# Projecting the memory between the steps of a causal attention, and deferring a norm

### Which function is being tuned?

```python
diff_out = _differential_attention(q_d, k_d, v_d, ...)
mla_out = _rms_norm(_latent_attention(q_m, k_m, v_m), mla_out_g[l])      # 8 heads, causal
x = x + jnp.concatenate([diff_out, mla_out], axis=-1) @ w_out[l]

# _memory_cross_attention(h = rms_norm(x, norm_cross_g), mem_n = rms_norm(mem, norm_mem_g))
q = (h @ w_q).reshape(b, s, MEM_HEADS, MEM_HEAD_DIM)                     # 4 heads of 128
kv = (mem_n @ w_kv).reshape(b, n_mem, 2, MEM_HEADS, MEM_HEAD_DIM)
sc = jnp.einsum('bshd,bmhd->bhsm', q, kv[:, :, 0]) * MEM_HEAD_DIM ** -0.5
o = jnp.einsum('bhsm,bmhd->bshd', softmax(sc), kv[:, :, 1])
x = x + o @ w_o
```

### What does the change do?

The 8 tiles of "memkv" go ahead of "out", and the gaps of the latent attention from the fifth on are placed in the middle of these tiles and after them. The latent attention's scores keep only the second pair of banks. The norm of the memory moves into the second to fourth gap of the latent attention, with its sums in a bank of the linear layers. The norm "cross" becomes a deferred one (the class is in the kernel already): its input is split with the gain alone, tile by tile as "out" adds to x, and the root goes into the copies of "memq" out of PSUM. Several tiles get other places, so the first loads of expert weights wait for other events.

```diff
-          ("ukv", MLA_HEADS, 1, P, S), ("out", KT, KT, P, S),
-          ("memkv", 8, KT, P, NMEM), ("memq", 4, KT, P, S), ("memo", KT, 4, P, S),
+          ("ukv", MLA_HEADS, 1, P, S), ("memkv", 8, KT, P, NMEM),
+          ("out", KT, KT, P, S), ("memq", 4, KT, P, S), ("memo", KT, 4, P, S),
...
             def pe_scores(self, pe, n):
-                before = m - (len(self.banks) if n >= len(self.banks) else 2)
+                before = m - (len(self.banks) if n >= len(self.banks) or self.after else 2)
...
-        for k in range(len(mla.groups)):
-            mla.number(k)
-            mla.beside[k] = []
+        mla.banks = pairs[1:]
...
-        for k, stages in enumerate(at_group):
-            mla.beside[k + 1] += stages
-        fl += [mla, n_mo.part(3), n_mo.root(), n_mo.spread()]
-        n_cross = Norm("cross", KT, S, x_tile, lambda k: vec("norm_cross", k), h_tile, hi, lo,
-                       lambda e: wait_stage_evac(e, "out"),
-                       wait_dst=lambda e: (wait_products(e, "out")), early=True)
...
+        n_mem.sq = n_mem.total = AF[:, 0:4, :].rearrange("p k s -> p (k s)")
+        n_mem.bank = ps_lin[(BASE["memkv"] + 1) % BANKS]
+        mem_squares, mem_root, mem_out = n_mem.steps()
+        MEM_FROM = 4
+        mla_gaps = [[mla.gap(n)] + (at_group[n - 3] if 0 <= n - 3 < len(at_group) else [])
+                    for n in range(len(mla.groups) + 3)]
+        mla_gaps[1].append(mem_squares)
+        mla_gaps[2].append(On(tensor=lambda pe: wait_stage_evac(pe, "ukv")))
+        mla_gaps[2].append(mem_root)
+        mla_gaps[3].append(mem_out)
+        fl += [stage for here in mla_gaps[:MEM_FROM] for stage in here]
+        mem_beside, mem_middle = defaultdict(list), defaultdict(list)
+        for n, here in enumerate(mla_gaps[MEM_FROM:]):
+            (mem_beside if n % 2 else mem_middle)[n // 2] += here
+        fl.append(Linear("memkv", lambda k: mh[:, k, :], lambda k: ml[:, k, :], n_mem.ready, taker(mem_at),
+                         beside=mem_beside, middle=mem_middle))
...
+        fl += [On(tensor=handed_over), n_mo.part(3), n_mo.root(), n_mo.spread()]
+        n_cross = Deferred("cross", lambda k: vec("norm_cross", k), hi_q, lo_q, lambda e, k: wait_evac(e, BASE["out"] + k))
...
         fl.append(Linear("out", out_hi, out_lo, lambda k: s_diff.ready(k) if k < 4 else n_mo.ready(k - 4),
-                         *add_and_square(n_cross), beside=in_steps(n_mem, 0, 2, 4)))
-        fl.append(Linear("memkv", lambda k: mh[:, k, :], lambda k: ml[:, k, :], n_mem.ready,
-                         taker(lambda j: mk[:, j, :]), beside=in_steps(n_cross, 0, 0, 1)))
-        fl.append(Linear("memq", hi, lo, n_cross.ready, taker(lambda j: g(4 + j))))
+                         n_cross.take_act, n_cross.take_dve))
+        fl.append(n_cross.rest())
+        fl.append(Linear("memq", hi_q, lo_q, n_cross.ready, None, scaled(lambda j: g(q_at[j])), opening=n_cross))
...
         def wait_place(sp, r, extras=None):
-                first = {0: lambda: wait_products(sp, "memkv"), 2: lambda: need(sp, *n_cross.ready(KT - 1)),
-                         3: lambda: wait_products(sp, "memq"), 5: lambda: need(sp, *cross.last),
+                first = {0: lambda: wait_products(sp, "memq"), 1: lambda: need(sp, "turn_act", mem_v.t0 + 1),
+                         2: lambda: wait_stage_evac(sp, "memq"), 5: lambda: need(sp, *cross.last),
```

More of the change, by code:

```diff
@@ L398, in __init__ @@
                 self.total = H[:, 6, :] if early else self.sq
-                self.columns, self.at = width // P, 0
+                self.columns, self.at, self.bank = width // P, 0, ps_m
                 self.sq_tile = lambda k: self.sq[:, k * width:(k + 1) * width]
@@ L458, in scalar_root @@
                 need(act, "norm_pe", (self.name, "sum"))
-                done(act.activation(ROOTS[:, self.at:self.at + self.columns], ps_m[:, self.at:self.at + self.columns], ACT.Sqrt,
+                done(act.activation(ROOTS[:, self.at:self.at + self.columns], self.bank[:, self.at:self.at + self.columns], ACT.Sqrt,
                                     bias=col(C_EPS), scale=self.scale), "norm_act", (self.name, "root"))
@@ L500, in vector_out @@
                     done(dve.scalar_tensor_tensor(out=self.dst(k), in0=self.src(k), scalar=self.gain(k),
-                                                  in1=ps_m[:, 0:w], op0=ALU.mult, op1=ALU.mult),
+                                                  in1=self.bank[:, 0:w], op0=ALU.mult, op1=ALU.mult),
                          "norm_dve", (self.name, "h", k))
@@ L520, in tensor_sum @@
                 load_waits(pe, "const")
-                claim(pe)
+                if self.bank is ps_m:
+                    claim(pe)
                 if self.kt > 1:
@@ L526, in tensor_sum @@
                 for i in range(self.columns):
-                    last = pe.matmul(ps_m[:, self.at + i:self.at + i + 1], self.total[:, i * P:(i + 1) * P], ones_col,
+                    last = pe.matmul(self.bank[:, self.at + i:self.at + i + 1], self.total[:, i * P:(i + 1) * P], ones_col,
                                      start=True, stop=True)
@@ L536, in tensor_spread @@
                 for i in range(self.columns):
-                    last = pe.matmul(ps_m[:, i * P:(i + 1) * P], ROOTS[:, self.at + i:self.at + i + 1].to_broadcast([P, P]),
+                    last = pe.matmul(self.bank[:, i * P:(i + 1) * P], ROOTS[:, self.at + i:self.at + i + 1].to_broadcast([P, P]),
                                      ident, start=True, stop=True)
                 done(last, "norm_pe", (self.name, "spread"))
-                held.append(held_by or ("norm_dve", (self.name, "h", self.kt - 1)))
+                if self.bank is ps_m:
+                    held.append(held_by or ("norm_dve", (self.name, "h", self.kt - 1)))
             def tensor(self, pe):
@@ L1495, in program @@
                         causal_pv(lambda h, j: G[:, 12 + j, h * 64:(h + 1) * 64]), lambda o: h_tile(4 + o),
-                        lambda e: (need(e, "mla_act", "keys"), need(e, "rope_dve", ("mla_q", MLA_HEADS))),
-                        lambda e: None, BASE["out"],
+                        lambda e, c: (need(e, "mla_act", "keys"), need(e, "rope_dve", ("mla_q", MLA_HEADS))),
+                        lambda e: None, None,
                         wait_out=lambda e: need(e, "att_pe", ("values", diff.h0 + DIFF_HEADS - 1)),
                         outs=(ps_o,), after=diff, lazy=True)
-        for k in range(len(mla.groups)):
-            mla.number(k)
-            mla.beside[k] = []
+        mla.banks = pairs[1:]
         def diff_gain(dve, k, s, label):
@@ L1567, in program @@
         head_norm = DiffNorm()
-        out_hi = lambda k: AR[:, k if k < 4 else 4 + k, :]
+        out_hi = lambda k: GR[:, 8 + k, :] if k < 4 else AR[:, 4 + k, :]
         out_lo = lambda k: AR[:, (4, 5, 18, 19)[k] if k < 4 else 8 + k, :]
@@ L1574, in program @@
         n_mo.wait_tile = lambda e, k: need(e, "att_act", ("out", mla.o0 + k))
-        n_mo.sq_tile = lambda k: g((2, 3, 6, 7)[k])
+        n_mo.sq_tile = lambda k: (g(2), g(3), SC[:, 0, :], SC[:, 1, :])[k]
         n_mo.total = g(2)
@@ L1603, in program @@
[L1603 to L1606, removed]
+            [head_norm.finish(1), head_norm.spread(2)],
+            [head_norm.finish(2), head_norm.spread(3)],
+            [head_norm.finish(3), square(2)],
+            [high(0), high(1), added(2)],
+            [low(0), low(1), high(2), high(3)],
@@ L1607, in program @@
+            [low(2), low(3)]]
+        memv = lambda f: f.rearrange("p k (a s) -> p (k a) s", a=2)
+        raw1, mh, ml = memv(G[:, 20:24, :]), memv(AR[:, 0:4, :]), memv(GR[:, 20:24, :])
         n_mem = Norm("mem", KT, NMEM, lambda k: raw1[:, k, :], lambda k: vec("norm_mem", k),
                      lambda k: raw1[:, k, :], lambda k: mh[:, k, :], lambda k: ml[:, k, :],
-                     lambda e: (load_waits(e, "mem"), last_head(mla)(e)))
-        n_mem.sq = n_mem.total = H[:, 0:4, :].rearrange("p k s -> p (k s)")
@@ L1611, in program @@
-        n_mem.wait_src = lambda e: (load_waits(e, "mem"), need(e, *n_mo.ready(3)), need(e, *s_diff.ready(3)))
-        mk = memv(8)
+                     lambda e: load_waits(e, "mem"))
+        n_mem.sq = n_mem.total = AF[:, 0:4, :].rearrange("p k s -> p (k s)")
+        n_mem.bank = ps_lin[(BASE["memkv"] + 1) % BANKS]
+        mem_squares, mem_root, mem_out = n_mem.steps()
+        mem_k, mem_v_rows = memv(G[:, 6:8, :]), memv(AF[:, 20:22, :])
+        mem_at = lambda j: mem_k[:, j, :] if j < 4 else mem_v_rows[:, j - 4, :]
@@ new lines, in program, with handed_over @@
+        for n, here in enumerate(mla_gaps[MEM_FROM:]):
+            (mem_beside if n % 2 else mem_middle)[n // 2] += here
+        fl.append(Linear("memkv", lambda k: mh[:, k, :], lambda k: ml[:, k, :], n_mem.ready, taker(mem_at),
+                         beside=mem_beside, middle=mem_middle))
+        def handed_over(pe):
+            held.append(mla.last)
```

(19 more changed lines are left out.)

### What did one profiled run look like?

One profiled execution on the slowest core, in us unless ns is written; L12 is line 12 of the kernel. 1 busy time (PEld: TensorE's weight loads), 2 busy tenths in 40 slices (PEclk: granted clock), 3 DMA queues, 4 the chain that ended last, 5 costly groups with the idle time before them and its releaser, 6 DMA issues.

```text
span 2022.2 us, 27340 instructions
## 1 busy us (share of the span) xinstructions
PE 1881.0 (93%) x10882; PEld 1447.1 (72%) x10882; DVE 1056.4 (52%) x2003; ACT 759.7 (38%) x1606; POOL 123.1 (6%) x108
## 2 busy tenths in 40 slices
PE   6999888998997859999879999999999999999997
PEld 5665567786554437778777888888876688888886
DVE  6757656353211157775655444644567654444444
ACT  4455744441111146523443322322345542222222
POOL 0000000001212135010210000000000000000000
PEclk9999988999999969999999999999999999999998
DMA  5101213349999942122002233232321132323321
GB/s 192 43 10 31 89 45 110 141 149 400 410 410 408 402 173 74 61 66 74 2 1 85 90 103 94 86 112 89 99 73 43 32 105 94 104 92 95 95 94 42
DMA packets 72621, 248.58 MB, mean 123 GB/s; under 512 B 9218, under 2 KB 11522, under 8 KB 71600
## 3 DMA queue, kind: packets, MB, share of 16 engines
q1 hardware_dynamic: 67088, 235.65, 33.2%
q0 software_dynamic: 5408, 11.19, 1.6%
HBM read 242.62 MB, written 12.59 MB: 126 GB/s over the span
## 4 chain that ended last, share of the span: by engine, by line
PE 74%; DVE 7%; DMA 4%; ACT 3%; issue 1%; POOL 0%; DVEq 0%; POOLq 0%; SPq 0%; ACTq 0%
PE ps_pair L299 18%; PE ps_pair L300 18%; PE ps_pair L301 18%; PE ps_pair L2050 5%; DMA w_places<-w_experts 2%; PE ps_turn L2661 2%; PE ps_pair L892 1%; PE ps_out L2061 1%; PE ps_shared L2061 1%; DMA split_acts_as_f<-w_experts 1%; PE ps_out L923 1%; PE ps_pair L2653 1%; DVE g L2461 1%; PE ps_turn L904 1%; DMA g<-rows_h,g_as_int 1%
## 5 line engine op out<-in xcount | busy, mean ns | idle before, releaser
L299 PE MATMUL ps_pair<-split_acts,w_high 128*128 128x512 f32 (+1 forms) x1816 | 722.5, 398 | 25.0 <-DVE split_acts L626 13.2
L301 PE MATMUL ps_pair<-split_acts,w_low 128*128 128x512 f32 (+1 forms) x1816 | 706.0, 389 | 0.0
L300 PE MATMUL ps_pair<-split_acts,w_high 128*128 128x512 f32 (+1 forms) x1800 | 699.8, 389 | 0.0
L299 PEld LDWEIGHTS ps_pair<-split_acts,w_high 128*128 128x128 f32 x1816 | 344.5, 190 | 106.9 <-issue 27.2
L242 DVE TENSOR_TENSOR w_low<-w_raw,w_high 128x1024 fp32r<-128x1024 f32 (+4 forms) x249 | 281.6, 1131 | 258.2 <-ACT w_high L236 256.3
L301 PEld LDWEIGHTS ps_pair<-split_acts,w_low 128*128 128x128 f32 x1816 | 344.0, 189 | 72.2
L300 PEld LDWEIGHTS ps_pair<-split_acts,w_high 128*128 128x128 f32 x1800 | 342.3, 190 | 67.7 <-issue 1.9
L236 ACT ACTIVATE w_high<-w_raw 128x1024 fp32r<-128x1024 f32 (+4 forms) x249 | 242.8, 975 | 145.5 <-PE ps_pair L301 143.2
L372 DVE TENSOR_TENSOR x<-x,ps_pair 128x512 f32<-128x512 f32 x80 | 55.0, 687 | 140.6 <-PE ps_pair L301 140.6
L2288 DVE TENSOR_TENSOR g<-g,ps_pair 64x256 f32<-64x256 f32 x31 | 13.2, 425 | 177.1 <-ACT g L2232 177.1
L3254 ACT ACTIVATE split_acts<-h 128x512 fp32r<-128x512 f32 x44 | 27.9, 633 | 200.1 <-DVE h L3267 200.1
(11 more groups left out here) (562 smaller groups left out, 2392.9 us busy)
## 6 DMA issues: line engine op xcount, KB each, us to landing
w_raw<-w_gu SPq DMA_DIRECT2D x88, 512.0 KB, 3.5
split_acts_as_f<-w_experts SPq DMA_DIRECT2D x42, 1024.0 KB, 19.4
w_places<-w_experts SPq DMA_DIRECT2D x35, 1024.0 KB, 20.3
w_raw<-w_down SPq DMA_DIRECT2D x32, 448.0 KB, 3.2
w_raw<-w_gdnin SPq DMA_DIRECT2D x26, 512.0 KB, 3.6
w_raw<-w_out SPq DMA_DIRECT2D x24, 512.0 KB, 3.6
x<-w_experts SPq DMA_DIRECT2D x12, 1024.0 KB, 20.2
w_raw<-w_down SPq DMA_DIRECT2D x16, 512.0 KB, 3.5
```

Of the source, the lines that this page charges most:

```text
L299: pe.matmul(out, wh[:, k, :], self.high(k), start=(n == 0), stop=False)
L300: pe.matmul(out, wh[:, k, :], self.low(k), start=False, stop=False)
L301: last = pe.matmul(out, wl[:, k, :], self.high(k), start=False, stop=(n == self.kt - 1))
```

### How long did it take before?

| | |
|---|---|
| time, median of 3 runs | 2022.97 us (2021.37 to 2024.8) |
| profiled execution: time / span | 2024.49 us / 2022.2 us |
| TensorE matmul busy | 1881.0 us (93%) |
| VectorE busy | 1056.4 us (52%) |
| ScalarE busy | 759.7 us (38%) |
| TensorE's share of the chain that ended last | 74% |

### What was predicted before the run?

TensorE was taken to set the pace, except in the attention's tail and the memkv stretch. Terms -39 - 2 + 23 - 5 - 2 + 6 + 6 = -13 us took 2022.97 to about 2010 us, range 1998 to 2021.

### Faster or slower?

Run time stayed within half a per cent, up by 0.46%.

The changed kernel takes 2032.48 us (median of 7 runs, 2031.71 to 2036.8) against 2022.97 us of the kernel before (7 runs beside them, 2020.87 to 2026.84). The ratio is 1.0046, 95% interval 1.0035 to 1.0056: slower by about 9 us. The profiled spans are 2031.3 and 2022.2 us.

A forecast was written before the change was run, and what follows sets the result against it.

The forecast's parts named there:

- The forecast for this part of the kernel: From the latent attention to the query projection: savings and new costs sum to -13 us, which later stages should keep.
- 6 us on the opening: Start of the latent attention: the memory norm, its table loads and 16 VectorE operations move there, adding 6 us.
- Removing the query norm's queue from between the two projections: Between output and query projection: nearly all of a 40.5 us stretch goes, 1 us left for the last tile, saving 39 us.
- 2 us more for a better clock: Start of the output projection: about 2 us of low clock goes, its length otherwise kept.
- The stretch of 40.5 us that was read as memkv: Between output and query projection: said to hold memkv, 32.67 us busy at clock 0.87, with a 6.37 us TensorE wait.
- 0.4 us on each of 15 gaps: Latent attention: with one pair of banks every group waits for the last one's exponentials, adding 6 us.
- Filling 5 us of the idle tail: Latent attention's tail: about 5 us of memkv's matmuls fill its 6.4 us of idle time.
- 2 us of clock there: Latent attention's tail: a better clock gives some 2 us.
- 23 us for memkv's own matmuls: Inside the latent attention: 8 memkv tiles, 2.88 us each undisturbed, add 23 us.
- The way to the other side: Latent attention: serial score chain through ScalarE and VectorE, each gap over 1.5 us dearer, ending near 2032 us; slower 0.08.

### Why was the prediction wrong?

The main cause: the move of the memory projection (memkv) into the latent attention put 21.0 us of new cost there, where break-even allowed 12.5 (the 35.5 us that the later stages lost, less the 23.0 us of the projection's own matmuls). About half, 9.9 us, is the norm of the memory, whose work on ScalarE and VectorE now stands in the attention's chain: with the norm left out the kernel took 2024.89 us, as much as the kernel before it on that chip (2025.01 us). The other half, 11.1 us, is what stayed when the norm was gone. It is put down to the scores' single pair of PSUM banks and to the order of the gaps: the kernel before with these two alone took 2050.58 us, 25 us more, and its opening (from the first scores to those of the fifth group) was longer by the same 7.1 us that were left over in the opening here. With both pairs given back and the order kept it took 2037.17 us, and 5.8 of the opening's 7.1 us were gone. That the same holds inside the interleaved kernel is inferred; no run gave the pair back there.

The forecast for this part of the kernel was 13 us gained, and 8.4 us were lost. The 21.4 us between them are, term by term:

- 6 us on the opening, to which the memory's norm moves: this is the step that failed. The opening cost 16.4 us beside the half tile of memkv that runs in it. With the norm out it was still 7.1 us too long, so 9.4 us go with the norm and 7.1 us with the chain of scores and exponentials. The forecast named these causes but had no term for the clock there. TensorE's idle time with the norm out was only 1.2 us more than before; the rest of the 7.1 us is the granted clock, which stayed at 0.50 in the whole opening where the kernel before had 0.79.
- Removing the query norm's queue from between the two projections, 39 us and 2 us more for a better clock: right in kind, and 35.5 us in size. With the query norm deferred and nothing moved the kernel was faster by 8.9 us in its medians (2016.11 against 2025.01 us), and in the changed kernel TensorE stood idle for 0.03 us of the 68.92 us from the output projection to the transposes. The stretch of 40.5 us that was read as memkv held the end of one projection and the start of the next (memkv's first matmul started at 322.64 us, that of the query projection at 358.57, so 35.9 us), and the output projection still began at the low clock, its first matmul 0.77 us in both traces.
- 0.4 us on each of 15 gaps, 6 us: the gaps after the opening cost 8.9 us. There, too, scores waited for exponentials, 4.6 us in all.
- Filling 5 us of the idle tail that follows the attention's last scores, and 2 us of clock there: the tail gained 4.4 us. The two waits for VectorE's scaling went (1.55 and 1.67 us), and its clock rose from 0.71 to 0.89. The norm of the attention's output is still waited for, 2.0 us for its last sum and 0.6 us for its root, about as before.
- 23 us for memkv's own matmuls: right as work. Run in one piece after the attention, with the memory's norm in later gaps, they took 22.99 us, and from the first scores to the output projection that kernel took 24.8 us more than the changed one. So the filling worked, but much of what it filled was idle time and low clock that the move itself had brought: the attention of before had taken 60.9 us, and 89.5 us with one pair of banks and the order of the gaps.

The way to the other side was named, a serial chain through ScalarE and VectorE that ends near 2032 us, and it was given too small a chance. That its time was met is in part luck: it priced every gap at over 1.5 us, where the gaps beside memkv cost 8.9 us over twelve groups, and the memory's norm, which it left out, made up much of the difference.

Of TensorE's clock the runs show this. In the kernel before, the steady part of the attention ran at a granted clock of 1.00. With one pair of banks and the order of the gaps alone, TensorE's idle time in the attention rose by 9.8 us, the mean clock fell to 0.50 in the opening and 0.76 after it, and four scores of 512 keys took 3.78 us in place of 1.98. So the attention grew by 28.6 us, two thirds of it by the clock. The Trainium skill, page "TensorE: Matmul & The Clock Gate", section "What's actually happening", says that "the default state is throttled, and activity releases the throttle"; the traces agree: the clock was 0.50 in the opening with its waits, and 0.96 in the rest of the changed kernel, where memkv keeps TensorE busy. Which of the waits holds the clock down no run separates.

### What carries over to other kernels?

Before matmuls are moved into an attention to fill its gaps, count the PSUM banks that they take from its scores: here the halved banks and the order of the gaps by themselves cost 25 us, about as much as the filled gaps gave back. Small vector work that cost nothing under a long projection is not free in a chain that releases every group: the memory norm cost 9.9 us in the opening of the attention, and moving it to later gaps did not save that. Under the output projection, with the deferral alone, TensorE stood idle for only 0.6 us of 93.2 us. When two changes are made together, try each alone: the deferral by itself gained about 9 us.

### What did the runs show that was not expected?

Waits came with a loss almost three times their length: in the kernel before with one pair of banks and the order of the gaps, 9.8 us more of idle time went with an attention 28.6 us longer, the rest of it by the lower clock between the waits.

The order of a gap was also dearer than thought. In a gap VectorE scales one group's probabilities before it takes the next group's maximum, and ScalarE copies transposes before the next exponentials. In this order, with both pairs of banks and nothing between the gaps, the attention took 72.3 us in place of 60.9: 5.3 us more idle time, the rest at a lower clock. TensorE waited only 1.2 us for exponentials there, and 3.9 us for the norm of the differential attention, which had not been waited for. So it is not shown that the place of the scaling is the cause; the place of that norm in the gaps may be, and no run tells them apart.
